# Running sums of the decay logits on VectorE instead of TensorE in a chunked RWKV-7 recurrence

**Profiler page.** One profiled execution on the slowest core, in us unless ns is written; L12 is line 12 of the kernel. 1 busy time (PEld: TensorE's weight loads), 2 busy tenths in 40 slices (PEclk: granted clock), 3 DMA queues, 4 the chain that ended last, 5 costly groups with the idle time before them and its releaser, 6 DMA issues. The chain is left out here.

```text
span 3902.1 us, 72125 instructions
## 1 busy us (share of the span) xinstructions
PE 3513.0 (90%) x30760; PEld 2119.7 (54%) x30760; DVE 1870.9 (48%) x3213; ACT 682.0 (17%) x1244; POOL 1139.1 (29%) x1734
## 2 busy tenths in 40 slices
PE   6999999999999789999999999989877777777776
PEld 3456666666666546666688888476332323333322
DVE  1334544544544448887840000055465565555645
ACT  2223223223223112122120000011110110100101
POOL 2044334335335301001000000024444444444443
PEclk9999999999999989999999999999999999999999
DMA  9323222222222247776654344459999999999998
GB/s 377 119 69 80 58 72 71 67 72 67 71 72 64 51 159 247 224 251 211 219 186 167 144 158 173 161 222 423 397 427 428 427 427 427 427 428 428 427 427 362
DMA packets 473537, 906.04 MB, mean 232 GB/s; under 512 B 85197, under 2 KB 307106, under 8 KB 404130
## 3 DMA queue, kind: packets, MB, share of 16 engines
q0 software_dynamic: 73728, 536.90, 32.7%
q1 hardware_dynamic: 307808, 318.46, 24.8%
q10 hardware_dynamic: 91714, 46.43, 4.1%
HBM read 889.04 MB, written 12.68 MB: 231 GB/s over the span
## 5 line engine op out<-in xcount | busy, mean ns | idle before, releaser
L2695 PE MATMUL ps<-w_slots,diag 128*128 128x512 f32 x1920 | 899.9, 616 | 250.2 <-DMA w_slots<-in_peer_v,ixv 216.5
L2695 PEld LDWEIGHTS ps<-w_slots,diag 128*128 128x128 f32 x1920 | 358.2, 195 | 789.8 <-issue 458.6
L1006 PE MATMUL ps<-hT,w_slots 128*128 128x512 f32 (+1 forms) x1536 | 619.8, 537 | 4.2 <-PEq L231 2.2
L1696 PE MATMUL ps<-hT,w_slots 128*128 128x256 f32 (+1 forms) x1504 | 497.6, 487 | 6.9 <-PEq L667 4.9
L2202 POOL DMA_INDIRECT w_slots<-in_peer_v,ixv x244 | 268.0, 1098 | 599.7 <-PE ps L2695 510.2
L2433 DVE SCALAR_TENSOR_TENSOR junk<-w_slots,hT 128x2048 f32<-128x2048 f32 x128 | 293.5, 2293 | 269.5 <-DMA w_slots<-in_peer_u,ixu 268.9
L2433 DVE SCALAR_TENSOR_TENSOR junk<-ybT,hT 128x2048 f32<-128x2048 f32 x128 | 293.4, 2292 | 250.9 <-DMA ybT<-in_peer_u,ixu 250.4
L1696 PEld LDWEIGHTS ps<-hT,w_slots 128*128 128x128 f32 x1504 | 284.2, 191 | 180.3 <-issue 159.3
L1006 PEld LDWEIGHTS ps<-hT,w_slots 128*128 128x128 f32 x1536 | 271.3, 190 | 173.7 <-issue 149.1
L736 POOL TENSOR_TENSOR Ypart<-Ym,Sm 128x126 f32<-128x126 f32 (+22 forms) x496 | 186.6, 376 | 484.8 <-DMA Sm<-s_blocks 447.2
L880 DVE SCALAR_TENSOR_TENSOR w_slots<-ps,em,w_slots 128x64 f32<-128x64 f32 x448 | 106.5, 279 | 305.6 <-PE ps L1075 305.6
(11 more groups left out here) (428 smaller groups left out, 4361.7 us busy)
## 6 DMA issues: line engine op xcount, KB each, us to landing
w_slots<-in_w_mod SPq DMA_DIRECT2D x128, 512.0 KB, 5.7
w_slots<-in_w_in SPq DMA_DIRECT2D x56, 1024.0 KB, 6.2
w_slots<-in_w_in ACTq DMA_DIRECT2D x44, 1024.0 KB, 7.5
w_mod_ring<-in_w_mod SPq DMA_DIRECT2D x16, 2048.0 KB, 11.9
w_slots<-in_w_in SPq DMA_DIRECT2D x7, 4096.0 KB, 12.6
w_slots<-in_w_branch_a SPq DMA_DIRECT2D x4, 4096.0 KB, 12.6
w_slots<-in_w_branch_b SPq DMA_DIRECT2D x4, 4096.0 KB, 12.9
w_slots<-in_w_out SPq DMA_DIRECT2D x4, 4096.0 KB, 12.6
```

The lines of the kernel that those rows point to most:

```text
L1006: last = mm(ps[:, 4, t0:TOK], w[m % 2][:, k, :], hT[:, k, t0:TOK], start=(k == 0), stop=(k == KC - 1))
L1696: last = mm(out, w[m % SLOTS_W][:, k, :], hT[:, k, t0:TOK], start=(k == 0), stop=(k == KC - 1))
L2695: last = nc.tensor.matmul(ps[:, 4 * n + c, :], diag[:, k % 2, :], vb[k % NB][:, c * 512:(c + 1) * 512], start=False, stop=False)
```

**Old kernel.**

| what | before |
|---|---|
| time, median of 3 | 3908.92 us (3905.81 to 3910.05) |
| the profiled execution, span | 3902.1 us |
| TensorE busy over the span | 3513.0 us (90%) |
| VectorE busy over the span | 1870.9 us (48%) |
| GpSimd busy over the span | 1139.1 us (29%) |
| from 500 to 1400 us, steady turns: TensorE, VectorE, GpSimd busy | 864.93, 430.43, 361.19 us |
| L1034, TensorE's sums, from 500 to 1400 us | 24.3 us busy, 176 records |
| L1017, decay logits, same stretch | 25.5 us busy, 176 records |

**Computes.**

```python
def wkv7_scan(s0, r, decay, k, v, kk, kka, reverse):
    def step(state, inp):
        r_t, w_t, k_t, v_t, kk_t, kka_t = inp
        sa = jnp.einsum('bhvk,bhk->bhv', state, kk_t)
        state = state * w_t[:, :, None, :] - sa[..., None] * kka_t[:, :, None, :] + v_t[..., None] * k_t[:, :, None, :]
        return state, jnp.einsum('bhvk,bhk->bhv', state, r_t)
...
    def direction_inputs(wd, ad, d):
        w_log = -jax.nn.softplus(-(w0[d].astype(f32) + jnp.tanh(wd) @ w2[d].astype(f32))) - 0.5
        a = jax.nn.sigmoid(a0[d].astype(f32) + ad @ a2[d].astype(f32))
        k_dir = k * (1.0 + (a - 1.0) * k_a.astype(f32))
        return heads(jnp.exp(-jnp.exp(w_log))), heads(a), heads(k_dir)
...
    y_f, s_fwd = wkv7_scan(s0_fwd, rh, dec_f, k_f, vh, kk, kk * a_f, reverse=False)
    y_b, s_bwd = wkv7_scan(s0_bwd, rh, dec_b, k_b, vh, kk, kk * a_b, reverse=True)
...
def reference(...):
...
    rw_x, z_x, xbc_x, dt_x, gate_x = jnp.split(hx @ w_in[l], IN_SPLITS, axis=-1)
...
    ya_c, s_fwd, s_bwd = rwkv7_branch(centred_token_shift(rw_c, rw_mu[l]), rw_zero, rw_zero, *rw_params)
    ya_x, _, _ = rwkv7_branch(centred_token_shift(rw_x, rw_mu[l]), s_fwd, s_bwd, *rw_params)
...
    mix_x = merge_branches(ya_x, gated_group_rmsnorm(yb_x, z_x, ssm_norm_w[l]), gate_x, w_branch_a[l], w_branch_b[l], w_out[l])
    x = x + g1x * rms_norm(mix_x, norm_post1[l])
    h2x = rms_norm(x, norm_pre2[l]) * (1.0 + sc2x) + sh2x
    x = x + g2x * rms_norm(peer_ffn(h2x, peer_wq[l], peer_subkeys[l], peer_u[l], peer_v[l]), norm_post2[l])
```

**Change tried.** The logits are made with the channels on the partitions by one 97x512 product a direction. VectorE then makes suffix sums inside each chunk of 32 in place, in five doubling steps (spans 1, 2, 4, 8, 16; on 496, 480, 448, 384 and 256 elements a partition), and centres them with two further operations (16 and 496 elements), which write into the buffer of the exponentials. These operations stand between the steps of the chain: two doublings each after steps 9, 10, 12 and 13, and one with the centring after step 11 (direction 0) and after those of step 13 (direction 1), ahead of the shift of k and of step 14. TensorE's products with the triangle, its constants and their construction go. ScalarE's exponentials read SBUF instead of PSUM, in another order.

```diff
...
@@ -292,24 +290,14 @@
-                const(nc.gpsimd.memset(tri[:, :, :, :], 0.5))
...
-                    for e, base in ((0, 0), (1, -1)):
-                        sel(tri[:, d, e, :], ALU.is_ge, -0.5, base, -sign, [[sign, P]])
...
-                const(nc.gpsimd.tensor_tensor(tri[:, :, :, :].rearrange("p d e t -> p (d e) t"), tri[:, :, :, :].rearrange("p d e t -> p (d e) t"),
-                                              blocks[:, :].unsqueeze(1).broadcast_to([P, 4, P]), ALU.mult))
...
@@ -649,13 +637,13 @@
         before = lambda d, c: order[d][order[d].index(c) - 1]
         gram_ps = ps[:, 0:4, 0:12 * CH].rearrange("p b (e s t) -> p b e s t", e=2, s=6)
 
-        PA = Marks(sem("rw_pe_a"), "u0 u1 a0 k a1 gate cs0 kss cs1 r v bonus")
+        PA = Marks(sem("rw_pe_a"), "u0 u1 a0 k a1 gate kss r v bonus")
         PB = Marks(sem("rw_pe_b"), "g0 g1 kt0 kt1 kkt0 kkt1 at0 at1 vt bv0 bv1 wu0 wu1 wu2 wu3 m c zt")
         PD = Marks(sem("rw_pe_d"), " ".join(f"c{j}" for j in STEPS) + " y mean var")
-        AA = Marks(sem("rw_act_a"), "sg0 sg1 rate0 pad0 keep0 rate1 gate b0 i0 n0 sq b1 i1 n1 norm pad2 keep2 pad1 keep1")
+        AA = Marks(sem("rw_act_a"), "sg0 sg1 rate0 pad0 keep0 rate1 gate n0 b0 i0 sq n1 b1 i1 norm pad2 keep2 pad1 keep1")
         AB_ = Marks(sem("rw_act_b"), "kt0 kt1 kkt0 kkt1 at0 at1 vt bv0 bv1 wu0 wu1 wu2 wu3")
         AD = Marks(sem("rw_act_d"), "yf ysq std")
-        VA = Marks(sem("rw_dve_a"), "sh0a sh0b kdf0 kd0 kdf1 kd1 nmax nrec kk KK0 KK1 Kh0 Kh1 sh2a sh2b Ah0 Ah1 em0 em1 em2 rk sh1a sh1b bv")
+        VA = Marks(sem("rw_dve_a"), " ".join(f"{m}{d}" for d in range(2) for m in ("ra", "rb", "rc", "rd", "re", "rf", "cs")) + " sh0a sh0b kdf0 kd0 kdf1 kd1 nmax nrec kk KK0 KK1 Kh0 Kh1 sh2a sh2b Ah0 Ah1 em0 em1 em2 rk sh1a sh1b bv")
         VB = Marks(sem("rw_dve_b"), "gs0 gs1 st gi0 gi1 xtp me ce zt0 zt1")
         VD = Marks(sem("rw_dve_d"), " ".join(f"c{j}_{d}" for j in STEPS for d in range(2)) + " yc rec yn yl yb out")
         GA = Marks(sem("rw_pool_a"), "kfb aa0 aa1 rr0 rr1")
@@ -768,13 +756,12 @@
                     copy(out, ps[:, 4, s0 * SEQ:TOK], AA.did(f"keep{n}"), scale=shifts[:, p, 2 * n:2 * n + 1])
 
                 def exps(d, p):
-                    act.wait_ge(*PA.by(f"cs{d}", p))
-                    need(act, GA, f"rr{d}", p - 1)
-                    need(act, VA, "em2", p - 1)
-                    edge = chunked(ps[:, 7, :])[:, :, (CH - 1) * (1 - d):(CH - 1) * (1 - d) + 1]
+                    act.wait_ge(*VA.by(f"cs{d}", p))
+                    edge = e_at(d)[:, :, (CH - 1) * (1 - d):(CH - 1) * (1 - d) + 1]
+                    nc.scalar.activation(chunked(eng[:, d, :]), e_at(d), ACT.Exp, scale=-DECAY).then_inc(*AA.did(f"n{d}"))
                     nc.scalar.activation(e_in[:, d, :, d * CH:d * CH + 1], edge, ACT.Exp, scale=-DECAY).then_inc(*AA.did(f"b{d}"))
-                    nc.scalar.activation(e_at(d), chunked(ps[:, 7, :]), ACT.Exp, scale=DECAY).then_inc(*AA.did(f"i{d}"))
-                    nc.scalar.activation(eng[:, d, :], ps[:, 7, :], ACT.Exp, scale=-DECAY).then_inc(*AA.did(f"n{d}"))
+                    act.wait_ge(*AA.by(f"b{d}", p))
+                    nc.scalar.activation(e_at(d), e_at(d), ACT.Exp, scale=DECAY).then_inc(*AA.did(f"i{d}"))
 
                 def decay_gate(d, p):
                     act.wait_ge(*PA.by(f"u{d}", p))
@@ -880,6 +867,24 @@
                         stt(state(d, c), ps[:, 6, d * HEAD:(d + 1) * HEAD], em[:, z % 2, d, c:c + 1], state(d, c),
                             ALU.mult, ALU.add).then_inc(*VD.did(f"c{j}_{d}"))
 
+                def running(d, p, *steps):
+                    x = chunked(eng[:, d, :])
+                    for n in steps:
+                        name, span = ("ra", "rb", "rc", "rd", "re")[n], 1 << n
+                        dve.wait_ge(*(VA.by(f"r{'abcd'[n - 1]}{d}", p) if n else AA.by(f"sg{d}", p)))
+                        tt(x[:, :, 0:CH - span], x[:, :, 0:CH - span], x[:, :, span:CH], ALU.add).then_inc(*VA.did(f"{name}{d}"))
+
+                def centred(d, p):
+                    x, whole = chunked(eng[:, d, :]), chunked(eng[:, d, :])[:, :, 0:1]
+                    dve.wait_ge(*VA.by(f"re{d}", p))
+                    need(dve, GA, f"rr{d}", p - 1)
+                    if d == 0:
+                        nc.vector.tensor_scalar(e_at(d)[:, :, CH - 1:CH], whole, 0.5, None, ALU.mult).then_inc(*VA.did(f"rf{d}"))
+                        stt(e_at(d)[:, :, 0:CH - 1], whole.broadcast_to([P, NC, CH - 1]), 0.5, x[:, :, 1:CH], ALU.mult, ALU.subtract).then_inc(*VA.did(f"cs{d}"))
+                    else:
+                        nc.vector.tensor_scalar(e_at(d)[:, :, 0:1], whole, 0.5, None, ALU.mult).then_inc(*VA.did(f"rf{d}"))
+                        stt(e_at(d)[:, :, 1:CH], whole.broadcast_to([P, NC, CH - 1]), -0.5, x[:, :, 1:CH], ALU.mult, ALU.add).then_inc(*VA.did(f"cs{d}"))
+
                 for i in turns:
                     p, z = i + 1, i - 1
                     A, B, Z = p < PAIRS, 0 <= i < PAIRS, 0 <= z < PAIRS
@@ -912,7 +917,16 @@
                         tt(bonus[:, i % 3, :], ps[:, 7, 0:SEQ], v_s[:, SEQ:TOK], ALU.mult).then_inc(*VA.did("bv"))
                     for j in range(4, NC - 2):
                         chain(j, z)
+                        if A and j in (9, 10):
+                            running(0, p, *((0, 1), (2, 3))[j - 9])
+                        if A and j == 11:
+                            running(0, p, 4)
+                            centred(0, p)
+                        if A and j in (12, 13):
+                            running(1, p, *((0, 1), (2, 3))[j - 12])
                     if A:
+                        running(1, p, 4)
+                        centred(1, p)
                         shift(0, p, 0, k_s[:, :])
                     chain(NC - 2, z)
                     if A:
@@ -1013,9 +1027,7 @@
                         pe.wait_ge(*AA.by("sg0", p))
                     else:
                         need(pe, AB_, "at0", p - 1)
-                    for n in range(NT):
-                        last = mm(ps[:, 7, n * P:(n + 1) * P], tanh_w[:, d, n * P:(n + 1) * P], lw2[:, d, :], start=True, stop=True)
-                    last.then_inc(*PA.did(f"u{d}"))
+                    mm(ps[:, 7, :], lw2[:, d, :], tanh_w[:, d, :], start=True, stop=True).then_inc(*PA.did(f"u{d}"))
 
                 def rate_logit(d, p):
                     pe.wait_ge(*AA.by(("sg1", "rate0")[d], p))
@@ -1027,12 +1039,6 @@
                     for k in range(2):
                         last = mm(ps[:, 4, 0:SEQ], lg2[:, k, :], gate_g[:, k, :], start=(k == 0), stop=(k == 1))
                     last.then_inc(*PA.did("gate"))
-
-                def sums(d, p):
-                    pe.wait_ge(*AA.by(("rate1", "n0")[d], p))
-                    for n in range(NT):
-                        last = mm(ps[:, 7, n * P:(n + 1) * P], eng[:, d, n * P:(n + 1) * P], tri[:, d, 0, :], start=True, stop=True)
-                    last.then_inc(*PA.did(f"cs{d}"))
 
                 def gram(d, e, i):
                     if e == 0:
@@ -1245,8 +1251,6 @@
                     if A:
                         gated(p)
                     chain(14, z)
-                    if A:
-                        sums(0, p)
                     if Z:
                         outputs(0, z, i)
                     piece("r", 0, 4)
@@ -1254,7 +1258,6 @@
                         need(pe, AB_, "vt", i)
                         pe.wait_ge(*AA.by("sq", p))
                         mm(ps[:, 5, :], head_ones[:, :], rn[:, :], start=True, stop=True).then_inc(*PA.did("kss"))
-                        sums(1, p)
                     piece("r", 4, KC)
                     if Z:
                         outputs(1, z, i)
@@ -1268,7 +1271,7 @@
                         solved(1, i)
                     piece("v", 4, 6)
                     if Z:
-                        need(pe, AA, "n1", p)
+                        need(pe, AA, "rate1", p)
                         need(pe, AD, "std", z - 1)
                         pe.wait_ge(*AD.by("ysq", z))
                         mm(ps[:, 7, 0:SEQ], head_mean[:, :], ysq[:, :], start=True, stop=True).then_inc(*PD.did("var"))
...
```

More of the change, by code:

```diff
@@ L141, in hybrid_block @@
         head_mean = sb("head_mean", [P, P])
-        tri = sb("tri", [P, 2, 2, P])
         below = sb("below", [P, 2, 2, P])
@@ L158, in hybrid_block @@
         mg_pe, mg_w, mg_first = Marks(sem("mg_pe"), "ga gb A B"), [sem("mg_w0"), sem("mg_w1")], [sem(f"mg_first{c}") for c in range(4)]
-        rwkv(nc, sb, sem, ps, a, rows, tiles, ident, ones, head_ones, head_mean, tri, below, par, col, silu_c, modT, hT, ya_out, ya_dram,
+        rwkv(nc, sb, sem, ps, a, rows, tiles, ident, ones, head_ones, head_mean, below, par, col, silu_c, modT, hT, ya_out, ya_dram,
              flat_slots, w_tiles, ss_pe, dt_w, dt_proj, ss_loads)
@@ L171, with front @@
 PP = ["k_k", "k_a", "om_ka", "r_k", "ln_w", "ln_b"]
```

(9 more changed lines are left out.)

**Outcome.** Change in run time: +1.0%.

The changed kernel takes 3948.24 us (median of 4, 3943.24 to 3950.91) against 3908.86 us before: ratio 1.0102, 95% interval 1.0088 to 1.0116. It is slower by 1.0%.

The account below looks back on a forecast made before the run. TensorE, busy 864.93 of 900 us, bounds the recurrence unless another engine comes last; the delayed solution makes turns 1.1 us longer, plus 0.4 us: over 15 turns about +22 us, less 2 us from the first, 3929 us, range 3900 to 3950.

Parts of the forecast that it names:

- TensorE's gain of 2.2 us a turn: Triangle products of 1.16 and 1.05 us leave TensorE in each turn of the recurrence: 35 us over 16 pairs.
- VectorE's new work: 2,576 elements a partition a direction on VectorE, near 3.8 us, 7.7 us a turn for both, mostly in its idle time.
- The wait for step 14: About 2.7 us of new VectorE work ahead of step 14 closes it at about 968.5 us; TensorE, wanting it at 966.7, stalls 1.8 us.
- leaves some 0.4 us of the 2.2: What the 1.8 us stall before step 14 was to leave of TensorE's 2.2 us a turn.
- The solve: GpSimd's solve, slowed by 7.7 us of VectorE work, delivers about 3.5 us later; TensorE waits, turn 1.1 us longer.
- 0.45 us lost for each us of VectorE work: Rate of GpSimd's loss in the solve: a step of 0.44 us takes 0.86 us beside a VectorE operation of 0.75 us.
- the slack, 2.4 us: Time between the end of the solution's transpose, 981.9 us, and TensorE taking it up at 984.29 us.
- The 0.4 us that I allowed for waits behind the solution: VectorE's work behind the transpose starts later and TensorE's additions wait for it at times: 0.4 us more.
- 1.5 us a turn: Forecast growth of a turn: 1.1 us from the late solution and 0.4 us for TensorE's additions waiting on VectorE.
- the forecast's own path: GpSimd's slowed solve, its transpose, then TensorE waiting for the solution until about 985.4 us in each turn.

**Why the prediction was right, and what it left out.**

**The main cause: two paths of a turn grew by nearly the same amount, and either alone makes the kernel about 1% slower.** One is TensorE's wait for VectorE's step 14 of the chain, 1.8 us a turn, with a lower clock behind it that cost some 2.5 us a turn. The other is GpSimd's triangular solve, which VectorE's two-input additions slowed from 28.4 to 31.8 us a turn, so that without the first wait TensorE waits for the solution. Five kernels show it. The changed kernel, with both, takes 1.0102 of the time before. Without the late step 14 (moved ahead of the new operations) it takes 1.0119; without most of the slowed solve (one-operand operations in place of the sums, step 14 as late) 1.0081; without both 0.9998, with interval 0.9988 to 1.0007. Two-input operations of the same sizes, put into the kernel before with nothing else changed, give 1.0108.

**TensorE's gain of 2.2 us a turn: right, and worth nothing.** The triangle products are gone. But their gain lay ahead of the products with the solution, and those had a mean slack of only 1.65 us to come forward by. With both causes of the loss taken away they came forward by 1.0 us, and the stretch behind them grew by 1.1 us, most of it idle time. The turn was 74.18 us against 74.12 us before.

**VectorE's new work: right in size.** I reckoned 7.7 us a turn. The groups of the profile after give 6.8 us for the doublings and 1.3 us for the two wide centring operations (74.8 us and 14.6 us from 500 to 1400 us, over 11 turns), 8.1 us.

**The wait for step 14: right in length, too low in price.** I put it at 1.8 us a turn; it measured 1.74 us as a mean of 15 waits (26.1 us), and 1.82 us in the 14 steady turns. What I left out is TensorE's clock. Behind 13 of the 14 waits the granted clock fell to 0.50, for some 6.8 us seven times and some 3.4 us six times; in one of the long ones eight records of a projection took 3.78 us where they took 1.99 us. Over all stretches of a turn the falls cost 2.56 us. That step, a stall that "leaves some 0.4 us of the 2.2", failed: the wait and the clock together cost over 4 us. The turn's books nearly close: -2.2 us for the products that left, +2.4 us of idle time (0.9 before, 3.3 after; 1.8 of it is this wait) and +2.6 us for the clock make +2.8 us, and 2.89 us were measured. With the solve relieved and only this wait left, a turn took 76.27 us.

**The solve: right in mechanism and size, wrong in its slack.** I predicted 3.5 us of delay; the solve grew by 3.4 us and the end of the transpose moved by 2.9 us. The size was partly luck. I used 0.45 us lost for each us of VectorE work, but the two rows I named (a step of 0.86 in place of 0.44 us beside an operation of 0.75 us) give 0.56, and so 4.3 us; over the whole solve it came to 0.42. I took the slack, 2.4 us, from one turn; the mean of 14 turns is 1.65 us. Where this path alone was slowed, by the two-input load in the kernel before, TensorE waited 2.0 us a turn and the turn grew by 3.2 us: 2.6 us of added idle time and 0.5 us for the clock, which fell in only 3 of 14 turns. The 0.4 us that I allowed for waits behind the solution is borne out: TensorE's idle time there rose from 0.5 to 1.0 us a turn in the changed kernel.

The Trainium skill, "SBUF — State Buffer", section "Who interferes with whom", says that a VectorE instruction with two SBUF inputs contends with a GpSimd instruction that reads SBUF, and one with a single SBUF input, outside the two-port modes, doesn't. The runs agree in the main: a solve of 31.9 us with two-input operations, 29.5 us with one-input ones in the same places, 28.4 us without them. The one-input operations were also shorter, 5.3 us a turn in all against 8.1 us, so not all of the relief is shown to come from the number of inputs. The last 1.1 us are unexplained.

**Why the time came out inside the range all the same.** 3929 us was forecast and 3948 us measured: a loss of 39 us where 20 us were forecast, 2 us from the upper end of the range. The forecast added 1.5 us a turn, the turn really grew by 2.9 us. The forecast had TensorE waiting for the solution in every turn. In the profile after it waits for it in one turn of 14 and else comes for it 1.0 us late on average, since the other path, with the clock that I had left out, is as slow. That the forecast's own path would have given a loss as large if it had been the only one (1.0108 to 1.0119) is shown by the kernels above, but in the changed kernel it is hidden. The direction rests on a mechanism that holds; that the time fell inside the range owes something to the range's width.

**What stays open.** Why the clock fell behind nearly every wait of 1.8 us for step 14 and behind only some of the longer waits for the solution isn't shown, nor how short a gap can be and still have a fall behind it: gaps of 0.5 to 0.8 us at step 14 had none, and in the kernel with both causes taken away it fell in two turns, behind gaps of 1.61 and 1.83 us. The clock's price is worked out from the granted clock in the profile and agrees with the books of the turn within some 0.5 us, but no kernel had the fall without a wait. Nor was a kernel tried whose solve takes 28.4 us beside the change, so whether TensorE's 2.2 us can be had at all isn't shown.

**What to carry to other kernels.**

Work moved to an idle engine is paid for in two currencies: its place in the order (here 2.7 us ahead of an operation that the busy engine waits for) and what it does to a third engine through shared memory access (here 3.4 us on a GpSimd chain that had 1.65 us of slack). Read the slack of each path as a mean over many turns, and price a wait of a saturated TensorE with the clock that may fall behind it, which is also to be read over many turns: the one turn looked at first here was among the dearest. When removing one suspected cause leaves the time where it is, remove the other alone and then both: two parallel paths of equal length hide each other in a profile, where only one of them shows as a wait.

**What the runs showed of the hardware.**

- In the changed kernel TensorE had 14 gaps of 1.76 to 1.86 us in its work, in front of the first outputs of a turn. Behind 13 of them the granted clock was 0.50 (1.2 GHz), for some 3.4 us (six) or some 6.8 us (seven). In the kernel with one-operand operations and step 14 late, 13 of 14 gaps of 1.94 to 2.06 us at the same place did the same. Gaps of 0.5 to 0.8 us there, in three other kernels, had no such fall behind them.
- The length of a gap alone did not decide it. At the products with the solution, gaps of 0.8 to 4.0 us in the kernel with the two-input load were followed by a fall in 3 of 14 turns (behind 2.99, 3.96 and 3.21 us, not behind 3.26 us), and gaps of 2.0 to 3.3 us in the changed kernel with step 14 first in 8 of 14.
- A GpSimd two-input subtraction of 128x128 took 0.46 us in 15 of 16 turns of the kernel before and 0.91 us beside back-to-back two-input VectorE operations. Over a whole solve 8.1 us of such VectorE work cost 3.4 us. One-input VectorE operations (128x512, 2.21 us for four) left solve steps of 0.45 us as they were.
